# A two-layer diffusion trunk with mixtures of experts: the shared expert moved into later passes, gate before up in the first passes, another order of passes

### Which function is being tuned?

```python
def moe(x, router, router_bias, w_gate, w_up, w_down, ws_gate, ws_up, ws_down):
    scores = jax.nn.sigmoid(x @ router)
    sel = scores + router_bias
    ...                                   # groups, then the TOP_K = 8 experts of each token
    wsel = wsel / jnp.sum(wsel, axis=-1, keepdims=True) * ROUTED_SCALE
    combine = jnp.sum(one_hot(eidx, N_EXPERTS) * wsel[..., None], axis=-2)
    h = silu(einsum('btd,edf->btef', x, w_gate)) * einsum('btd,edf->btef', x, w_up)
    routed = einsum('btef,efd->btd', h * combine[..., None], w_down)
    shared = (silu(x @ ws_gate) * (x @ ws_up)) @ ws_down
    return routed + shared
```

### What was edited?

The order of passes in a round becomes A B B B A A D B. Passes 1 to 5 do gate first and then up, and the queue reloads the gate half as soon as it is free. The shared expert is worked off wholly inside the passes: gate in pass 6, up in pass 10, down in passes 14 and 16; gate and up use one buffer in turn (`ggb`). Down of expert 2 (layer 0) and slot 4 (layer 1) are loaded ahead of the passes. Dummy transposes (`keep_clock`) stand in the router's part in place of the shared matmuls. The plan of the extra items moves from pass 1 to pass 5. Left out of the diff below are the renumbered semaphore steps (`6 * L` becomes `PLAN_STEPS * L`).

```diff
-BODY = "ABABABDB"
+BODY = "ABBBAADB"
-SHARED_UP, SHARED_DOWN = 4, (11, 19)
+SHARED_GATE, SHARED_UP, SHARED_DOWN = 6, 10, (14, 16)
+HALVED, EXTRAS = 5, 5
...
-        sh_gate_w = [v.rearrange("p (k f) -> p k f", k=KD) for v in (ring[:, 2, 4096:6144], place4[:, 0:2048])]
-        sh_up_w = ggb[:, :, :].rearrange("p s n -> p (s n)").rearrange("p (k f) -> p k f", k=KD)
+        sh_in_w = ggb[:, :, :].rearrange("p s n -> p (s n)").rearrange("p (k f) -> p k f", k=KD)
...  refill(L, p), on the sync queue
+                elif p <= HALVED:
+                    eng.wait_ge(s.plan_pe, PLAN_PE[f"gate_done_{p}"] + PLAN_STEPS * L)
+                    for n, e in gates:
+                        load_half(gate_place(n % GATE_SLOTS), 0, a["moe_w_gate"][L, e], gate_loaded(n))
                 eng.wait_ge(s.gu_done, done)
                 if p == 0:
                     for n, e in gates:
                         load_half(gate_place(n % GATE_SLOTS), 1, a["moe_w_up"][L, e], gate_loaded(n))
-                    eng.wait_ge(s.sh_summed, 4 * L + 1)
-                    if L == 0:
-                        load_down(down_place(2), a["moe_w_down"][L, 2], s.down2_loaded)
-                    else:
-                        load_gate_up(gate_place(4), a["moe_w_gate"][L, 4], a["moe_w_up"][L, 4], s.slot4_loaded)
+                elif p <= HALVED:
+                    for n, e in gates:
+                        load_half(gate_place(n % GATE_SLOTS), 1, a["moe_w_up"][L, e], gate_loaded(n))
...  moe_loads, between refills
+                    if p == SHARED_GATE + 1:
+                        eng.wait_ge(s.sh_summed, 4 * L + 1)
+                        load_shared_in(sh_in_w, a["shared_w_up"][L], s.shared_up_loaded)
...  what is loaded ahead of the passes, and what it waits for
-                          (15, (s.mod_summed, 14)), (14, (s.wout_half, 1)), ("sh_gate", (s.wout_half, 1)),
-                          (0, (s.mod_summed, 13)), (1, (s.mixer_done, 2)), ("in2", (s.mod_summed, 15)),
-                          (3, (s.mod_done, 5)), ("sh_up", (s.x_new, 2))])
+                          (15, (s.mod_summed, 14)), (14, (s.wout_half, 1)),
+                          (0, (s.mod_summed, 13)), (1, (s.mixer_done, 2)), (2, (s.mod_summed, 15)),
+                          (3, (s.mod_done, 5)), ("sh_gate", (s.x_new, 2))])
...
-            moe_loads(1, [("router", (s.o_normed, 2)), ("sh_gate", (s.mixer_done, 3)), ("in0", (s.mixer_done, 5)), ("in1", (s.mixer_done, 6)),
+            moe_loads(1, [("router", (s.o_normed, 2)), ("in4", (s.mixer_done, 3)), ("in0", (s.mixer_done, 5)), ("in1", (s.mixer_done, 6)),
...
-                          ("down3", (s.mod_summed, 24)), ("down4", (s.mod_done, 9)), ("sh_up", (s.x_new, 6))])
+                          ("down3", (s.mod_summed, 24)), ("down4", (s.mod_done, 9)), ("sh_gate", (s.x_new, 6))])
...  TensorE
+                    if p > HALVED:
+                        gate_up(s, j, lanes(p, GATE_SLOTS), wait_loaded)
+                        return
+                    eng.wait_ge(s.xg_act, j + 1)
+                    eng.wait_ge(s.xg_dve, j + 1)
+                    wait_loaded()
+                    half_gate_up(j, 0, lanes(p, GATE_SLOTS), s.plan_pe)
+                    half_gate_up(j, 1, lanes(p, GATE_SLOTS), s.gu_done)
...
-                eng.wait_ge(s.shared_gate_loaded, 16 * (L + 1))
-                shared_in(sh_gate_w[L], 0, 0, 0, 4)
                 for b in range(4):
                     rest_in_bank(0, b)
-                shared_in(sh_gate_w[L], 0, 0, 4, KD)
+                keep_clock(0, 8)
                 for b in range(4):
                     rest_in_bank(1, b)
+                keep_clock(0, 6)
...
-                shared_in(sh_gate_w[L], 0, 1, 0, 4)
+                keep_clock(0, 7)
...
                 half_gate_up(L * PASSES, 1, lanes(0, GATE_SLOTS), s.gu_done)
-                shared_in(sh_gate_w[L], 0, 1, 4, KD).then_inc(s.sh_summed, 1)
...  one_pass(p)
-                    if opens:
+                    if p == EXTRAS:
                         plan_extras()
+                    if p == SHARED_GATE:
+                        shared_gate()
                     if p == SHARED_UP:
                         shared_up()
```

More of the change, by code:

```diff
@@ L178 @@
 PLAN_DVE = {"keys_ready": 1, "cols_ready": 2, "nb_ready": 3, "m_cols_ready": 4}
-PLAN_PE = {"keys_spread": 1, "ids_done": 2, "gate_done": 3, "hi_done": 4, "table_done": 5, "extra_done": 6}
+PLAN_PE = {"keys_spread": 1, "ids_done": 2, "gate_done": 3, "hi_done": 4, "table_done": 5}
+PLAN_PE.update({f"gate_done_{p}": 5 + p for p in range(1, HALVED + 1)})
+PLAN_PE["extra_done"] = 6 + HALVED
+PLAN_STEPS = len(PLAN_PE)
 SEMAPHORES += PAIR_SEMAPHORES + [f"x{L}_{n}" for L in (0, 1) for n in ["loaded"] + PAIR_SEMAPHORES]
@@ L577, in refill @@
                 if p == 0:
-                    eng.wait_ge(s.plan_pe, PLAN_PE["gate_done"] + 6 * L)
+                    eng.wait_ge(s.plan_pe, PLAN_PE["gate_done"] + PLAN_STEPS * L)
+                    for n, e in gates:
+                        load_half(gate_place(n % GATE_SLOTS), 0, a["moe_w_gate"][L, e], gate_loaded(n))
+                elif p <= HALVED:
+                    eng.wait_ge(s.plan_pe, PLAN_PE[f"gate_done_{p}"] + PLAN_STEPS * L)
                     for n, e in gates:
@@ L615, in moe_loads @@
                     elif e == "sh_gate":
-                        load_shared_in(sh_gate_w[L], a["shared_w_gate"][L], s.shared_gate_loaded)
-                    elif e == "sh_up":
-                        load_shared_in(sh_up_w, a["shared_w_up"][L], s.shared_up_loaded)
+                        load_shared_in(sh_in_w, a["shared_w_gate"][L], s.shared_gate_loaded)
                     elif e in (14, 15):
@@ L622, in moe_loads @@
                         eng.dma_start(ggb[:, :, :], gain_rows(0)).then_inc(s.gains_loaded, 16)
-                    elif e in ("in0", "in1", "in2", "in3"):
+                    elif e in ("in0", "in1", "in2", "in3", "in4"):
                         q = int(e[-1])
@@ L1192, in pass_gate_up @@
                 def pass_gate_up(p):
+                    j = L * PASSES + p
                     def wait_loaded():
@@ L1197, in wait_loaded @@
                             eng.wait_ge(sem[f"slot{q}_loaded"], times * 32 + first_)
-                    gate_up(s, L * PASSES + p, lanes(p, GATE_SLOTS), wait_loaded)
+                    if p > HALVED:
[6 more added lines that the diff above has]
+                    half_gate_up(j, 1, lanes(p, GATE_SLOTS), s.gu_done)
                 def pass_down(p):
@@ L1334, in shared_down, with shared_gate @@
                     ins.then_inc(s.sh_summed, 1)
+                def shared_gate():
+                    eng.wait_ge(s.shared_gate_loaded, 16 * (L + 1))
+                    shared_in(sh_in_w, 4, 0)
+                    shared_in(sh_in_w, 4, 1).then_inc(s.sh_summed, 1)
                 def shared_up():
                     eng.wait_ge(s.shared_up_loaded, 16 * (L + 1))
-                    shared_in(sh_up_w, 4, 0)
-                    shared_in(sh_up_w, 4, 1).then_inc(s.sh_summed, 1)
+                    shared_in(sh_in_w, 4, 0)
+                    shared_in(sh_in_w, 4, 1).then_inc(s.sh_summed, 1)
                 def one_pass(p):
@@ L1361, in one_pass @@
                             eng.wait_ge(s.s_ready, L * PASSES + 3)
-                            eng.wait_ge(s.sh_silu, L + 1)
                         scatter(s, j - 1, 0, 1 - i, opens)
@@ L1379, in one_pass @@
                         plan_table()
-                    if opens:
+                    if p == EXTRAS:
                         eng.wait_ge(s.xtable_ready, 2 * L + 2)
+                    if p == SHARED_GATE:
+                        eng.wait_ge(s.sh_silu, L + 1)
                     if p == SHARED_UP:
@@ L1832, in shared_silu @@
                     eng.wait_ge(s.sh_summed, 4 * L + 1)
-                    eng.activation(shg.rearrange("p c t -> p (c t)"), PS[:, 0, :], ACT.Silu).then_inc(s.sh_silu, 1)
+                    eng.activation(shg.rearrange("p c t -> p (c t)"), PS[:, 4, :], ACT.Silu).then_inc(s.sh_silu, 1)
                 def copy_plan():
@@ L1844, in group @@
                         silu(s, j)
-                        if first and i == 0:
+                        copy_hidden(s, j)
+                        if isinstance(it, int) and it * 2 + i == SHARED_GATE:
                             shared_silu()
-                        copy_hidden(s, j)
                         if first and i == 0:
@@ L1857, in moe @@
                 group(0, False, True)
-                with eng.Fori(1, (PASSES - len(BODY)) // 2) as it:
+                for it in range(1, SHARED_GATE // 2 + 1):
+                    group(it, False)
+                with eng.Fori(SHARED_GATE // 2 + 1, (PASSES - len(BODY)) // 2) as it:
                     group(it, False)
@@ L2409, in moe @@
                 copy_gathered(s, L * PASSES)
-                eng.wait_ge(s.plan_pe, PLAN_PE["keys_spread"] + 6 * L)
```

(11 more changed lines are left out.)

### Where does the old version spend its time?

The page is one execution under the profiler, slowest core; times in us unless marked ns, Lnnn a source line. Parts: engine busy times, 40 slices in busy tenths (PEclk is TensorE's granted clock), DMA queues, the critical chain, the costliest instruction groups (busy, mean ns, idle before and its releaser), DMA issues.

```text
span 1379.4 us, 24072 instructions
## 1 busy us (share of the span) xinstructions
PE 1292.3 (94%) x9563; PEld 664.9 (48%) x9613; DVE 465.6 (34%) x1185; ACT 342.4 (25%) x695; POOL 18.4 (1%) x23
## 2 busy tenths in 40 slices
PE   7989999999999988989989999999999998998995
PEld 5757547444444433444434554644544444443442
DVE  2557534323232222222231363542223222222223
ACT  2167032212221211212131243422122122111122
POOL 2100000000000000000000000000000000000000
PEclk9999999999999999999999999999999999999999
DMA  9896899899999999999998465999999999999993
GB/s 348 216 368 246 329 368 368 337 399 408 420 420 421 421 421 420 420 420 421 416 388 298 165 218 183 364 373 399 403 420 421 420 420 421 420 420 420 420 420 146
DMA packets 114508, 507.89 MB, mean 368 GB/s; under 512 B 19036, under 2 KB 27424, under 8 KB 64352
## 3 DMA queue, kind: packets, MB, share of 16 engines
q1 hardware_dynamic: 113136, 503.42, 91.3%
q0 software_dynamic: 1008, 2.45, 0.6%
q10 hardware_dynamic: 256, 0.49, 0.1%
HBM read 504.18 MB, written 2.14 MB: 367 GB/s over the span
## 4 chain that ended last, share of the span: by engine, by line
PE 69%; DMA 22%; DVE 4%; ACT 2%; SPq 2%; issue 2%; ACTq 0%; DVEq 0%
PE PS L854 67%; DMA ring<-in_moe_w_up 13%; DMA W<-in_moe_w_up 6%; DMA W<-in_mod_w 2%; SPq L554 1%; DVE W L2165 1%; DMA ring<-in_mod_w 1%; PE PS L1145 1%; DVE hT L2010 0%; PE PS L862 0%; PE PS L1471 0%; ACT W L1744 0%; ACT W L1743 0%; DVE W L2162 0%; DVE diag L2032 0%
## 5 line engine op out<-in xcount | busy, mean ns | idle before, releaser
L854 PE MATMUL PS<-ring,W 128*32 128x512 f32 (+5 forms) x3112 | 582.9, 576 | 25.0 <-DMA W<-in_moe_w_up 13.2
L854 PE MATMUL PS<-W 128*128 128x128 bf16 (+7 forms) x3114 | 482.5, 367 | 12.8 <-DMA ring<-in_moe_w_up 6.9
L854 PEld LDWEIGHTS PS<-ring,W 128*32 128x32 f32 (+2 forms) x3112 | 180.0, 121 | 242.7 <-issue 228.1
L854 PEld LDWEIGHTS PS<-W 128*128 128x128 bf16 (+4 forms) x3114 | 224.1, 111 | 137.0 <-issue 126.8
L854 PE MATMUL PS<-W,junk 128*128 128x128 bf16 x848 | 116.7, 219 | 0.0
L2296 DVE TENSOR_TENSOR diag<-PS,diag 128x512 f32<-128x512 f32 x100 | 69.2, 692 | 139.3 <-ACT diag L1798 139.3
L854 PE MATMUL PS<-ring,hT 128*128 128x512 f32 x256 | 114.4, 596 | 0.8 <-issue 0.5
L2273 DVE SCALAR_TENSOR_TENSOR W<-W,PS 128x256 f32<-128x256 f32 x52 | 25.0, 480 | 261.7 <-ACT W L1785 261.7
L2290 DVE COPY W<-PS 128x512 f32<-128x512 f32 x53 | 36.7, 692 | 221.3 <-PE PS L854 221.3
L854 PE MATMUL PS<-diag,W 128*128 128x512 bf16 (+2 forms) x374 | 101.3, 394 | 8.9 <-issue 7.8
L1798 ACT CAST diag<-PS 128x512 bf16<-128x512 f32 x100 | 58.5, 585 | 190.9 <-PE PS L854 190.9
(11 more groups left out here) (278 smaller groups left out, 836.8 us busy)
## 6 DMA issues: line engine op xcount, KB each, us to landing
ring<-in_moe_w_down SPq DMA_DIRECT2D x104, 1024.0 KB, 24.3
ring<-in_moe_w_gate SPq DMA_DIRECT2D x88, 1024.0 KB, 21.0
ring<-in_moe_w_up SPq DMA_DIRECT2D x88, 1024.0 KB, 24.0
W<-in_moe_w_gate SPq DMA_DIRECT2D x41, 1024.0 KB, 20.5
W<-in_moe_w_up SPq DMA_DIRECT2D x41, 1024.0 KB, 24.1
W<-in_moe_w_down SPq DMA_DIRECT2D x25, 1024.0 KB, 23.6
ring<-in_mod_w SPq DMA_DIRECT2D x28, 768.0 KB, 9.1
ring<-in_mod_w SPq DMA_DIRECT2D x16, 1024.0 KB, 10.7
```

The costliest lines, as they stand in the source:

```text
L854: return eng.matmul(out, lhsT, rhs, start=first, stop=last, skip_group_check=True)
```

### How fast was the old version?

| | |
|---|---|
| median of three runs | 1382.48 us |
| the profiled execution | 1381.2 us, span 1379.4 us |
| TensorE (PE) busy | 1292.3 us, 94% |
| VectorE, ScalarE busy | 465.6 us, 342.4 us |
| transfers | 507.89 MB, mean 368 GB/s |
| chain that ended last | PE 69%, DMA 22%, DVE 4% |

### What was expected?

It took transfers at 420 GB/s to bound the expert stages, with 17.5 us lost in early holes. About 7 us in the first layer and 5 to 6 in the second made 12.5 us off: 1370 us, between 1362 and 1379.

### Faster or slower?

The kernel now needs 1.7% more time.

The changed kernel took 1406.7 us (median of four runs, 1403.11 to 1410.12) beside 1382.99 us for the kernel before: ratio 1.0167, interval 1.0151 to 1.0184, so it is slower by some 23 us. The profiled execution had 1403.11 us and a span of 1401.3 us.

The account below looks back on a forecast made before the run.

Parts of the forecast that it names:

- The step of the prediction that failed: Expert stages from about 429 us: transfers run at 420 GB/s and the stage ends when the bytes have passed.
- The early holes: First passes of both expert stages: 17.5 us of transfer time lost against 420 GB/s; about 7 us regained in first layer.
- The router's part: Ahead of the passes: twelve shared K steps leave the front, partly replaced by dummy transposes, estimated 2 us a layer.
- The shared expert in the passes: Expert stages: the shared expert's matmuls move to passes that wait on transfers; no separate size given.
- The rival: Start of expert stages: three B passes ask for nine experts before the queue fills, holes only move; about 1387 us, chance 0.08.

### Why was the prediction wrong?

I had forecast 12.5 us off, by earlier reloads that fill the holes in the transfers at the start of each expert stage. The kernel got some 23 us slower instead.

**The main cause is the order of the passes.** With the order alone changed in the kernel before it took 1408.4 us where that kernel had 1383.6 us; with the order alone put back in the changed kernel it took 1379.8 us in place of 1406.7 us. Everything else in the change together makes the kernel 0.28% faster (interval 0.16 to 0.41%).

**How the order costs time.** A B pass needs three experts, 9 MB, which at the measured 420 GB/s take 9 x 1.0486 / 0.42 = 22.5 us; A and D need 6 MB, 15.0 us. TensorE needs 16.43 us for any of them. So in B passes the transfers fall behind TensorE, in A and D passes they gain on it, and the places for weights (six for gate and up, five for down) carry what was gained. Three Bs in a row want 67.4 us of transfers within 49.3 us of TensorE. Measured, passes 11 to 13 of the first layer took 66.7 us at 420 GB/s, 3.5 us of shared down within; TensorE waits in the second and third. With the order put back, passes 11 to 14 (B A B A, ten experts) take 69.3 us, the same shared down within, and none of them waits. By the time from one turn of the hidden rows to the next, the waits for weights in the first layer come to 28.7 us (2.5, 7.2, 6.7, 5.6, 6.7 in passes 5, 12, 13, 20, 21, the slower matmuls behind each wait within); with the order put back they come to 15.8 us. From pass 0's turn to the last pass's, the first layer took 465.6 us against 452.7, the second 467.6 against 452.4.

These waits alone need not lose time, since the transfers run at 420 GB/s all the while: what they gain in the light passes, the next run of Bs uses up. Behind the last run no other follows, and what is gained there is of no use. This shows in when the last down of the 26 passes lands. The second layer from pass 0's turn to that landing, and from there to the last pass's turn (length, busy us of PE, PEld, DVE, ACT, POOL, then PEclk, DMA share, GB/s), first in the kernel before, where the last pass turns its rows 0.1 us ahead of that landing:

```profile
895.47:1347.83 452.36, 431.84 (x3674) 202.30 (x3698) 130.10 (x296) 89.91 (x153) 0.50 (x1) 0.98 1.01 414
```

in the changed kernel (what still moves in the second stretch is mostly 3 MB for an extra item behind the passes):

```profile
902.08:1354.83 452.75, 432.71 (x3809) 211.17 (x3809) 125.54 (x286) 87.54 (x149) 0.50 (x1) 0.97 1.00 411
1354.83:1369.65 14.82, 13.80 (x178) 6.17 (x176) 4.65 (x10) 2.60 (x4) 0.00 (x0) 1.00 0.58 227
```

and in the kernel before with the order alone changed:

```profile
910.92:1362.57 451.65, 420.45 (x3506) 194.12 (x3532) 125.90 (x287) 87.32 (x149) 0.50 (x1) 0.97 1.00 413
1362.57:1376.85 14.28, 13.10 (x175) 5.97 (x168) 4.25 (x10) 2.60 (x4) 0.00 (x0) 1.00 0.60 231
```

With the order put back in the changed kernel the landing comes 452.2 us behind pass 0's turn and the last turn 0.2 us later. In the first layer the landing comes 453.0 us behind pass 0's turn in the kernel before, 451.9 in the changed one, 452.4 with the order alone changed and 451.9 with it put back; the last turn comes 1.3 us ahead of it, 13.7 and 13.4 us behind it, and 0.8 us behind it. So the weights arrive as early in either order, and the new order leaves TensorE 13 to 15 us of passes to do behind the last of them, in each layer. Against the order put back that is 27.5 us for both layers (13.7 and 14.8 us, less 0.8 and 0.2), beside the 26.9 us between the two kernels. Its last wait is in pass 21; the four passes behind, A A D B, run at TensorE's own pace, while with the order put back the last wait is in pass 22. The equal landing times suggest that the runs of Bs in the first two rounds cost nothing by themselves; no run had them in these rounds alone, so this is not shown.

**The step of the prediction that failed** is its first: that the stage ends when its bytes have passed, so that the bytes lost at the start are the price. The bytes passed as early as before (452.8 us behind pass 0's turn in the second layer, where the kernel before had 452.4), and the stage ended 14.8 us behind them. That the last bytes and the last pass end together held for the old order and was taken over for the new one; the term for TensorE's work behind the last weights stood at nothing.

**The early holes.** I had counted on 7 us from the first layer's first passes. Against 420 GB/s the kernel before loses 13.8 us from 225 to 326 us, the changed kernel 11.2 us from 223 to 282 us: 2.6 us better. The first stretch still has only 288 GB/s. The changed kernel loses these 2.6 us again in the light passes 7 and 15 to 17 (407, 407, 391 and 411 GB/s), so that its last weights landed 1.2 us sooner behind pass 0's turn than before in the first layer and 0.4 us later in the second. With the order put back the stages from pass 0's turn to the last pass's were no shorter either (452.7 and 452.4 us, before 451.7 and 452.3). So the earlier reloads brought the stages nothing that the runs show; 12.5 us was my sum for them and the shorter front together. I had also placed the three Bs in passes 2 to 4; the round begins with an A, so they are passes 3 to 5, and passes 1 and 2 leave the queue unfilled as before (383 and 381 GB/s).

**The router's part.** I had put 2 us a layer on the twelve shared K steps taken out of it and 1.99 us on the four behind pass 0. With the order put back, pass 0's hidden rows are turned 2.3 us earlier in each layer, counted from the write of the layer's new x ahead of it, not 4. The four steps alone had taken 1.99 us, so little is left for the twelve, whose place dummy transposes took in part; what took up the rest is not shown. This was mis-sized, not wrong, and over two layers it is about what the change without the new order is worth (3.7 us).

**The shared expert in the passes.** I said its matmuls would move to passes that wait on transfers. They did not: its gate is in pass 6, its up in 10, its downs in 14 and 16, and in the changed order none of these waits. TensorE's work ahead of a run of Bs hardly matters all the same: with 14 of 16 K steps of the shared gate left out, 6.0 us of TensorE a layer, the kernel took 1405.2 us in place of 1406.7, as the wait in pass 12 of the first layer grew from 5.0 to 9.3 us. So the shared expert's move is not the cause, though TensorE's busy time (1310.5 against 1292.3 us) could suggest it: with the order put back, and the shared expert where the change has it, that is 1296.5 us.

**The rival had the right cause and the wrong place.** I had named three Bs in a row as the strongest way to a slower kernel, at 1387 us and a chance of 0.08, as a start-up matter before the queue has filled. The run in the first round is the one with the least waits, 2.5 us in the first layer and 4.4 in the second; those in the second and third rounds have 11 to 15 us each, and the time is lost behind the last. Had I set 22.5 us of transfers a B against 16.4 us of TensorE, from rates and pass times that were in view, I would have seen that TensorE waits in such runs; to see the loss I would also have had to ask how much TensorE has to do behind the last weights.

**Not the queue's turn.** The waits are for downs because with five places the last down of a B behind a B is asked for only when the pass before is done, and it lands some 15 us later behind 6 MB of gates and ups. With the downs put ahead of these the waits went to the ups, 11.3 us at a time, and the kernel took 1412.5 us. Here the order of the loads changed what TensorE waits for and saved nothing. The Trainium skill, "DMA: Bandwidth & Descriptors", in "Queues, rings and completion order", says that descriptors on each engine are consumed in ring order; the trace agrees: in the changed kernel the six gates and ups issued behind pass 11 land one behind the other from 441.87 to 454.85 us, and the down issued behind them at 441.59 us lands at 457.39, 15.8 us after its issue.

### What carries over to other kernels?

Where transfers and compute are near balance over a stage, compare their needs pass by pass, not by their sums. Then ask when the last bytes land and how much compute must still follow them: here that was 0.2 us with heavy and light passes in turn and 14.8 us with the heavy ones in runs, at nearly the same landing time. A transfer rate at its ceiling says that the transfers are busy, not that the stage ends with them, and a wait in the middle need not be a loss. Two one-line runs, the part undone and the part alone, told in this case what TensorE's busy time suggested wrongly.

### What had not been expected of the hardware

The granted clock of TensorE fell behind the longer waits. In pass 12 of the changed kernel, with one wait of 5.0 us in it, the mean was 0.86 and TensorE was busy for 18.61 us with what takes 16.42 us at the full clock. From 457.52 to 465.00 us, right behind that wait:

```profile
457.52:465.00 7.48, 7.47 (x52) 2.16 (x56) 1.73 (x4) 1.48 (x3) 0.00 (x0) 0.71 1.01 422
```

A mean of 0.71 is a mixture of the two levels, 2.4 and 1.2 GHz. The four passes of the first layer with long waits (12, 13, 20, 21: 5.0, 3.8, 4.1 and 4.4 us) had 0.86, 0.87, 0.92 and 0.85; pass 5 with 2.5 us, and passes without a wait, had 1.00. The length of a wait alone does not decide it: in the kernel before, one of 3.36 us ended at 491.33 and one of 3.37 us at 528.58, and behind them, up to the next turn, the clock was

```profile
491.33:499.64 8.31, 8.15 (x70) 2.99 (x71) 0.90 (x3) 0.38 (x1) 0.00 (x0) 1.00 1.02 423
528.58:539.62 11.04, 10.88 (x70) 3.27 (x72) 0.91 (x3) 0.38 (x1) 0.00 (x0) 0.75 1.02 421
```

So a wait can make a pass longer by more than its own length: pass 12 is 7.2 us longer than a pass without one, 5.0 us of it the wait and 2.2 us slower matmuls. The Trainium skill, "TensorE: Matmul & The Clock Gate", in "What's actually happening", has the throttled level as the default that activity releases; the trace agrees with a clock that falls behind idleness and is back at 1.00 in the passes that follow.
